# Unread matmuls on TensorE around three changes of programs in an encoder kernel

## The diff under test

A helper issues matmuls whose result nobody reads; each starts and stops its own sum. It is called in five places: at the end of attend, at the start and the end of combine, at the start of mix and at the end of ssm. The waits ahead of the calls make sure that the bank is free and the operands are there.

```diff
+def keep_awake(pe, out, lhs, rhs, count):
+
+    for _ in range(count):
+        pe.matmul(out, lhs, rhs, start=True, stop=True)
...
@@ attend_stage, end of TensorE's program
+            pe.wait_ge(masked, 4 * STEPS)
+            keep_awake(pe, sc[:, 0], hT[0][:, 0, 0:P], hT[0][:, 0, 0:512], 30)
@@ combine_stage, start
+            keep_awake(pe, fb[:, 0], hT[0][:, 0, 0:P], hT[0][:, 0, 0:512], 4)
             for n in range(1, KT):
                 if n >= 2:
                     pe.wait_ge(w_lo, n - 1)
@@ combine_stage, end
             for c in range(NCH):
                 spread_shares(KT - 1, c)
+            pe.wait_ge(f_out, 2 * FT)
+            keep_awake(pe, fb[:, 0], select[:, 0], both[:, 0:512], 22)
@@ mix_stage, start
+            pe.wait_ge(w_hi, 1)
+            keep_awake(pe, tb[:, 0, 0], wh[:, 0, 0:P], wh[:, 0, 0:512], 20)
             for i in range(TILES + 1):
@@ ssm_stage, end
                 last.then_inc(y_done, 1)
+            pe.wait_ge(g_hi, 2)
+            pe.wait_ge(out, 3 * NT)
+            keep_awake(pe, pj[:, 0], wh[:, 0, 0], wh[:, 0, 0:4].rearrange("p k t -> p (k t)"), 10)
```

## What the kernel has to compute

```python
for i in range(DEPTH):                       # DEPTH = 2
    if i % 2 == 0:
        x = x + _attention_mixer(_rmsnorm(x, attn_norm[j]), w_in, w_out)
        # q, k, v of three groups of heads; softmax over a window; the groups are
        # weighted by softmax of their lse ("shares"); times silu(z); @ w_out
    else:
        x = x + _ssm_mixer(_rmsnorm(x, ssm_norm[j]), ...)
        # u, z = hn @ w_in; scan forward and backward over positions;
        # gl = gelu(y); y = gl * sigmoid(gl @ w_glu + b_glu) * silu(z); @ w_out
return _rmsnorm(x, final_norm)
```

## Baseline

| what | value |
|---|---|
| median of 3 runs | 2269.71 us (2268.22 to 2272.26) |
| the profiled execution, its time | 2267.95 us |
| its span | 2266.1 us |
| TensorE busy | 2186.9 us, 97% |
| mean granted clock of TensorE | 0.988 |
| start to start of matmuls of 512 columns, granted clock 0.50 | 0.43 us |
| the same, granted clock 1.00 | 0.23 us |
| last matmul of attend ends; first of combine starts | 1392.5; 1402.4 |
| first instruction of mix; first matmul of mix | 1550.3; 1556.5 |
| last matmul of ssm ends; first of close starts | 2019.8; 2023.2 |

### Its profile

How to read it: one execution, slowest core, us unless ns; L and a number is a source line. 1 busy time by engine, 2 the same in 40 slices (tenths; PEclk the granted TensorE clock), 3 DMA queues, 4 the chain that set the end, 5 groups by cost and what they waited for, 6 DMA issues and landing times. The chain is left out here.

```text
span 2266.1 us, 36225 instructions
## 1 busy us (share of the span) xinstructions
PE 2186.9 (97%) x13834; PEld 1827.1 (81%) x13834; DVE 1109.0 (49%) x2482; ACT 816.8 (36%) x2096; POOL 880.2 (39%) x1310
## 2 busy tenths in 40 slices
PE   7999999999999999999999997997999999978998
PEld 7788888888888888888888885885888887877886
DVE  6443333434444444433334333445537789986543
ACT  5233333333333333333333334333223332564221
POOL 5766666666666666662121110323001111322100
PEclk9999999999999999999999998998999999999999
DMA  5122222222222222223322223896335568896443
GB/s 192 53 85 83 81 87 87 87 87 76 84 81 80 83 87 86 87 87 89 88 70 64 74 64 102 312 339 218 127 108 160 172 182 230 307 254 186 153 161 112
DMA packets 146428, 292.34 MB, mean 129 GB/s; under 512 B 32976, under 2 KB 86864, under 8 KB 143184
## 3 DMA queue, kind: packets, MB, share of 16 engines
q1 hardware_dynamic: 138448, 268.00, 37.9%
q10 hardware_dynamic: 7808, 22.02, 2.7%
HBM read 173.74 MB, written 84.77 MB: 114 GB/s over the span
## 5 line engine op out<-in xcount | busy, mean ns | idle before, releaser
L934 PE MATMUL pj<-hT_hi,w_hi 128*128 128x512 f32 (+1 forms) x1704 | 607.7, 357 | 2.2
L934 PE MATMUL pj<-hT_hi,w_lo 128*128 128x512 f32 (+1 forms) x1704 | 607.0, 356 | 0.0
L934 PE MATMUL pj<-hT_lo,w_hi 128*128 128x512 f32 (+1 forms) x1704 | 605.7, 355 | 0.0
L605 POOL TENSOR_TENSOR att_sw<-att_sw,att_rope 128x1280 f32<-128x1280 f32 x47 | 198.4, 4222 | 538.5 <-DMA att_sw<-att_t 538.4
L934 PEld LDWEIGHTS pj<-hT_hi,w_hi 128*128 128x128 f32 x1704 | 322.0, 189 | 51.2 <-issue 5.0
L934 PEld LDWEIGHTS pj<-hT_lo,w_hi 128*128 128x128 f32 x1704 | 322.1, 189 | 44.2
L934 PEld LDWEIGHTS pj<-hT_hi,w_lo 128*128 128x128 f32 x1704 | 321.9, 189 | 43.0
L650 ACT ACTIVATE att_pr<-att_pr,att_stats 128x128 f32<-128x128 f32 (+2 forms) x480 | 213.1, 448 | 280.2 <-DVE att_stats L779 280.2
L688 ACT COPY att_t<-pj 128x512 f32<-128x512 f32 (+1 forms) x210 | 104.5, 507 | 286.8 <-PE pj L934 275.6
L577 POOL TENSOR_TENSOR att_prod<-att_power,att_ab 128x128 f32<-128x128 f32 x416 | 161.6, 420 | 8.4
L805 DVE TENSOR_TENSOR att_t<-att_t,att_rope 128x1280 f32<-128x1280 f32 x48 | 73.6, 1533 | 185.5 <-DMA att_sw<-att_t 184.6
(11 more groups left out here) (299 smaller groups left out, 4039.5 us busy)
## 6 DMA issues: line engine op xcount, KB each, us to landing
w_raw<-in_w_att_dram SPq DMA_DIRECT2D x72, 512.0 KB, 3.6
att_sw<-att_t SPq DMA_DIRECT2D x188, 160.0 KB, 3.3
o_scratch<-att_o SPq DMA_DIRECT2D x24, 640.0 KB, 5.5
comb_o<-o_scratch SPq DMA_DIRECT2D x24, 640.0 KB, 7.1
placed_f<-att_place SPq DMA_DIRECT2D x8, 1024.0 KB, 4.5
e_scratch<-att_place SPq DMA_DIRECT2D x8, 1024.0 KB, 4.5
comb_fpre<-placed_f ACTq DMA_DIRECT2D x16, 512.0 KB, 6.4
f_scratch<-comb_ft ACTq DMA_DIRECT2D x16, 512.0 KB, 6.6
```

What stands on the lines that cost most here:

```text
L605: pool.tensor_tensor(turn_half(n), turn_half(n), rope[:, 1], ALU.mult).then_inc(sin_done, 1)
L934: last = pe.matmul(pj[:, c % 3, 0:n], w[:, which, kt], h[:, kt, lo:lo + n], start=(r == 0), stop=(r == CHUNK_MMS - 1))
```

## Measured

Change in run time: +0.21%.

The kernel became slower: 2275.38 us (median of 20 runs, 2271.60 to 2280.43) against 2270.66 us (20 runs of the kernel before, 2267.86 to 2273.17). The ratio is 1.0021, 95% interval 1.0016 to 1.0027, or +4.7 us. The profiled execution of the changed kernel took 2276.20 us, its span is 2274.4 us. The two profiled executions lie 8.3 us apart in their spans, the medians only 4.7 us: what one trace shows late is no direct share of the 4.7 us.

What follows compares the result with a forecast made beforehand. TensorE, busy for 97% of the span, was taken to wait for others around the three changes of programs. Terms +0.3, -0.5 + 1.3 and 0 gave about 1 us slower: 2270.5 us, range 2265.5 to 2274 us.

Steps and rivals of the forecast that it cites:

- The higher clock brings nearly nothing to the end: Behind the three changes of programs: first matmuls quicker by 2.5, 2.4 and 2.8 us, 7.7 us in all, nearly none kept.
- The third change has 2.8 us to win, all waited away in close: Start of close: matmuls 2.8 us quicker, but TensorE waits for split blocks set by a load, ScalarE and VectorE; gain 0.
- Hold-up of mix by the 22 products, 1.4 us: End of combine: the 22 products end at 1551.3, about 1 us behind mix's old start; 1.4 us lost if they hold it.
- Second change, net +0.8 us (1.3 lost, 0.5 won): Combine to mix: 1.3 us lost to the hold-up, at most 0.5 us won before tile 0's last weight split.
- First change +0.3, third change 0: First: longer wait for VectorE's shares, gain 0 or 0.5 us loss, entered as +0.3; third: gain waited away for split blocks, 0.
- The sum: All three changes: +0.3, -0.5 + 1.3 and 0, given as about 1 us slower, 2270.5 us.

## Review

### Why the prediction was right on the side and wrong on the size

The measured outcome is a loss of 4.7 us, where about 1 us (2270.5 us, at most 2274) was forecast. About 1 us of the distance between 2275.4 and 2270.5 us is the starting point: the kernel before took 2270.7 us over 20 runs, and the forecast started from 2269.7 us over three.

The main cause found is at the second change of programs, between the programs combine and mix. The 22 unread products at the end of combine outlast what combine still had to do, so mix starts 1.0 to 1.2 us later. In the profiled execution, counted from the last real product of combine, the first sum of mix was 2.7 us late and the second 4.0 us. With the 22 and the 20 products of this change taken out of the changed kernel, the ratio to the kernel before fell from 1.0021 to 1.0011, so this change carries about half of the loss. With 12 products in place of 22 it fell to 1.0012, and, where only the second change had its products, from 1.0007 to 1.0000. Each of these ratios has 0.0006 to 0.0010 to either side, so the half is a rough share. With 44 in place of 12 the kernel took 3.4 us more by the medians, and no run of one reached into the range of the other: that unread products which hold up mix cost time is clear of noise.

The rest, 1.0011 (1.0002 to 1.0021) with the products of the second change left out, belongs to the first and third changes together; neither alone was clear of zero (1.0007 and 1.0008, each give or take 0.0009). Its cause is open.

Point by point:

- *The higher clock brings nearly nothing to the end.* Borne out: time at half clock fell from about 56 to 34 us, and no kernel became measurably quicker. At the first change the wait for the shares grew from 4.19 to 6.77 us (6.59 us with that change alone, where the transposes started within 0.2 us of their old time). At the second, tile 0 ended with the last weight split whether the 20 products at the start of mix ran at full or partly at half clock.
- *The third change has 2.8 us to win, all waited away in close.* The premise was one trace. The half clock at the start of close is seen in the trace of the kernel before alone (0.58 from 2025 to 2030). With only the first change's products, only the second's, and only the second's with 12, none of which touches the end of ssm, close started at full clock. With the ten products alone the mean clock was 0.9880 against 0.9875. And waits of 1.9 us for a split block, longer than the 1.2 us of the kernel before, came without the ten products as well (1.95, 1.89 and 2.26 us in these three traces).
- *Hold-up of mix by the 22 products, 1.4 us.* Right in mechanism and near in size: 1.21 and 1.04 us in two traces, 0 with 12 products, 6.0 with 44.
- *Second change, net +0.8 us (1.3 lost, 0.5 won).* This step failed in size: by the ratios the change cost about 0.0010, or 2.3 us, and 2.1 us in the trace with that change alone, 4.0 us in that of the changed kernel. The 0.5 us were never won, as the last weights came 1.3 us later against the start of mix. In the changed kernel's trace the clock then fell to half for 3.4 us behind the wait of 2.74 us for them, which cost tile 1 another 1.3 us.
- *First change +0.3, third change 0.* This step was mis-sized too: the two together measured 0.0011, 2.5 us, with an interval from 0.5 to 4.8 us. It counted longer waits as free; what made the two changes cost something is open for the most part. Three delays are seen in traces, and only the first, 0.8 us, is shown to come from the products. In two of five kernels with the ten products (the changed one and that with 12) these ended last: VectorE stood idle for 1.24 us ahead of close instead of 0.42. In all five the last block of close was split 31.4 to 32.1 us behind the start of close, where it took 29.1, 30.1, 30.5 and 31.8 us in the four traces without them. And in two of five traces with the first change's products a load in combine landed late, and combine took 129.4 and 130.6 us from the transposes of the shares to the last shares product instead of 127.3 to 128.2.
- *The sum.* The terms add up to 1.1 us, which from 2269.7 us gives 2270.8 and not 2270.5 us, and the hold-up that was worked out as 1.4 us stands in it as 1.3. Both slips are small beside the miss.

That the clock falls behind waits is seen in the changed kernel behind 2.74 us in mix and behind 1.93 and 1.91 us in close. It is no rule that every such wait does it: with only the second change's products, a wait of 1.89 us in close left the clock at 1.00. The Trainium skill, page "TensorE: Matmul & The Clock Gate", section "HAM oscillation — how this bites in real kernels", describes a matmul kernel that waits for a load between its K-tiles, whose waits are long enough that the clock is down again for each next K-tile. The trace of mix shows one such fall, behind the wait for the last of the eight weight slices: half clock from 1573.2 to 1576.6 us, where the kernel before had it up to 1561.6 us. Read this way, a clock kept up ahead of such a wait can be lost again behind it. Of the 20 executions of the changed kernel, the nine with a mean clock of 0.991 or 0.992 took 2277.6 us on average, the eleven with 0.993 or 0.994 took 2274.0. That goes with the reading; it does not show which fall made them longer.

Some differences between the profiles cannot be put down to the change. The changed kernel's profiled execution was 1.1 us behind before the first unread product. From the first matmul of ssm to the first of close it took 336.7 us, against 334.6 us before and 334.4 to 335.9 us in the seven others; 0.8 us of this is the later end of the ten products.

### What to carry to other kernels

Before the clock of TensorE is kept up over a pause, look at which wait ends last behind the pause: where a load or another engine sets the next wait, a quicker TensorE only waits longer (6.77 us for 4.19 here), and may drop its clock there. Unread products at the end of a program are real work for the change of programs: count them at the clock that they will find (here half clock for the first part, 7.09 us for 22), and let them end before the last landing, not after it (12 did here, and 22 did not). Take more than one trace before a low clock is counted as something to win: the half clock at the start of close stood in one trace of four. When several places are changed at once, a sum of small terms that are each "free" deserves a wider range, since hold-ups, late loads and falls of the clock may come on top of each other, as in the 4.0 us of mix.

### What the runs showed that was not expected

The 12 unread products at the end of combine did not keep the clock up into mix: the 20 that followed took 6.46 and 7.53 us in the two kernels with 12, against 4.83 to 4.85 us in the kernels with 22 and 44. So where the products ended early enough to hold up nothing, the clock fell in what was left of the pause, and where they ended late enough to keep it, they held up the next program. In this pause there was no count among the three that did both.

The start-to-start time of matmuls of 512 columns was 0.427 us at half clock and about 0.23 us at full clock. The Trainium skill, page "TensorE: Matmul & The Clock Gate", section "Wait — 56ns, not 53.3ns?", gives 426.7 ns and 215.7 ns for 512 columns. The first agrees, and for the second the trace decides: 0.23 us here.
